# Last expert's weights in halves, and a convolution stage merged with its layer norm

**Trace summary.** The page is one execution under the profiler, slowest core; times in us unless marked ns, Lnnn a source line. Parts: engine busy times, 40 slices in busy tenths (PEclk is TensorE's granted clock), DMA queues, the critical chain, the costliest instruction groups (busy, mean ns, idle before and its releaser), DMA issues. The chain is left out here.

```text
span 1054.2 us, 18744 instructions
## 1 busy us (share of the span) xinstructions
PE 910.0 (86%) x7258; PEld 664.7 (63%) x7258; DVE 413.8 (39%) x951; ACT 284.7 (27%) x591; POOL 274.2 (26%) x424
## 2 busy tenths in 40 slices
PE   7999999966998888884899999679869988897885
PEld 6988888954555555552787878269645555554553
DVE  5266784274111111112768786753551111111114
ACT  6355672131121111111521111352411111111103
POOL 1810000014432343211234343220133432342110
PEclk9999999997998999998689999989969999999998
DMA  7522112686999999995734452426859999999956
GB/s 235 179 44 51 42 42 73 248 353 249 412 415 417 418 412 415 420 421 191 217 84 125 121 132 73 96 63 241 358 205 388 414 416 418 417 416 419 420 224 254
DMA packets 111700, 277.70 MB, mean 263 GB/s; under 512 B 34888, under 2 KB 73112, under 8 KB 86986
## 3 DMA queue, kind: packets, MB, share of 16 engines
q1 hardware_dynamic: 96054, 253.74, 63.1%
q0 software_dynamic: 11424, 17.87, 4.7%
q10 hardware_dynamic: 4132, 4.86, 1.9%
HBM read 266.25 MB, written 27.45 MB: 279 GB/s over the span
## 5 line engine op out<-in xcount | busy, mean ns | idle before, releaser
L1988 DVE COPY areaB<-ps 128x512 f32<-128x512 f32 x66 | 45.6, 692 | 359.4 <-PE ps L1971 359.4
L1954 PE MATMUL ps<-ring,areaB 128*64 128x256 f32 x640 | 153.7, 396 | 26.7 <-issue 24.5
L1955 PE MATMUL ps<-ring,areaB 128*64 128x256 f32 x640 | 154.2, 397 | 0.0
L2000 POOL DMA_INDIRECT pair_rows<-areaB,idx x66 | 67.6, 1024 | 266.7 <-DVE areaB L1988 256.7
L1954 PEld LDWEIGHTS ps<-ring,areaB 128*64 128x64 f32 x640 | 87.8, 142 | 69.1 <-issue 29.3
L1979 ACT ACTIVATE v_rows<-ps 128x256 f32<-128x256 f32 x66 | 25.3, 383 | 274.5 <-PE ps L1955 274.5
L1055 PE MATMUL ps<-conv_x_high,pw_halves 128*128 128x272 f32 x512 | 89.7, 296 | 1.6 <-DVE areaS L1259 1.6
L1955 PEld LDWEIGHTS ps<-ring,areaB 128*64 128x64 f32 x640 | 87.9, 142 | 0.0
L1995 POOL DMA_INDIRECT areaC<-h_rows,idx x66 | 68.7, 1040 | 56.1 <-issue 45.7
L1976 ACT ACTIVATE areaB<-ps 128x512 f32<-128x512 f32 x66 | 39.4, 597 | 149.0 <-PE ps L1946 149.0
L1971 PE MATMUL ps<-ring,areaB 128*64 128x512 f32 x320 | 76.1, 593 | 1.6 <-DVE areaB L1985 1.6
(11 more groups left out here) (360 smaller groups left out, 1814.4 us busy)
## 6 DMA issues: line engine op xcount, KB each, us to landing
ring<-in_w_gate SPq DMA_DIRECT2D x40, 1024.0 KB, 25.3
ring<-in_w_up SPq DMA_DIRECT2D x40, 1024.0 KB, 28.0
ring<-in_w_down SPq DMA_DIRECT2D x40, 1024.0 KB, 26.9
areaA<-in_w_gate SPq DMA_DIRECT2D x12, 1024.0 KB, 21.0
areaA<-in_w_up SPq DMA_DIRECT2D x12, 1024.0 KB, 25.3
wring<-in_w_down SPq DMA_DIRECT2D x12, 1024.0 KB, 21.9
h_T<-in_w_gate SPq DMA_DIRECT2D x12, 1024.0 KB, 22.9
h_T<-in_w_up SPq DMA_DIRECT2D x12, 1024.0 KB, 25.2
```

The source lines that it names most:

```text
L1954: pe.matmul(ps[0:CAP, 2 + odd, 0:F], rows, ring_gate(ws)[:, k, :], start=(k == 0), stop=(k == KT - 1))
L1955: mm = pe.matmul(ps[CAP:P, 2 + odd, 0:F], rows, ring_up(ws)[:, k, :], start=(k == 0), stop=(k == KT - 1))
L1988: return v.tensor_copy(rows_out[:, s, :], ps[:, 5 + odd, :])
L2000: return gp.indirect_dma_start(pair_half_rows, bass.IndirectOffsetOnAxis(idx[:, RING + s:RING + 1 + s], 0), rows_out[:, s, :], None, bound ...
```

**Old kernel.**

| what | before |
|---|---|
| device time, median of 3 runs | 1061.65 us (1059.97 to 1063.12) |
| the profiled execution's own time | 1056.0 us |
| its span | 1054.2 us, 18744 instructions |
| TensorE matmul busy | 910.0 us (86%) |
| VectorE / ScalarE / GpSimd busy | 413.8 / 284.7 / 274.2 us |
| mean granted TensorE clock | 0.942 of full speed |
| DMA | 277.70 MB, mean 263 GB/s; 412 to 420 GB/s in the later slices of both expert stages |

**Reference program.**

```python
# the mixer of layer 1 (conv_module)
a = h @ w_pw1 + b_pw1                                   # 1024 -> 2048
u = a[..., :D_CONV] * sigmoid(a[..., D_CONV:])          # GLU
ext = concat([hist, u], axis=1)
c = depthwise_conv(ext, w_dw, width 31) + b_dw
c = silu(layer_norm(c, ln_g, ln_b))                     # over the 1024 channels, centred variance
y = c @ w_pw2 + b_pw2
return y, ext[:, -30:]
# the experts of each layer: top group of 4, then the top 2 of its 8 experts
hid = silu(h @ w_gate[e]) * (h @ w_up[e])               # 1024 -> 256
out += combine[:, e] * (hid @ w_down[e])                # 256 -> 1024
```

**Modification.** The layer norm of layer 1 no longer has a stage of its own: its work is done in the block of the convolution, without the barrier and the clear of semaphores between them (the clear moves to GpSimd at the start of the routing stage). After four blocks ("EARLY") the mean so far is taken as a shift; blocks are shifted into `h_T` on GpSimd, squared on ScalarE and added together on GpSimd while later blocks are still convolved; only the last block is shifted on VectorE and squared behind the convolution. The variance is formed as the mean of the shifted squares less the square of the shifted mean. The mean is subtracted from a block just before that block is scaled. The turning of the tail rows, the first weight loads of the second projection and their splits move ahead of the last block's taps, and six matmuls whose result nobody reads stand in the gaps of TensorE. Of the last position in the expert ring, gate and up are moved in two halves of the contraction each, and TensorE waits for either half on its own.

```diff
@@ conv_stage, TensorE
                         pe.wait_ge(conv_done, k + 1)
                         pe.wait_ge(seg_step, 7 * (k + 1))
+                        if k == EARLY:
+                            pe.wait_ge(shift_ready, 1)
+                            pe.wait_ge(squares_gathered, 1)
+                            for c in range(2):
+                                pe.matmul(sum_banks[:, c, :], shift_back, shift[0:1, c * TH:(c + 1) * TH], start=True, stop=False)
...
                     sums(KT - 2)
+                    ln.turn_tail(pe)
                     taps(KT - 1)
-                    sums(KT - 1)
+                    ln.tensor(pe, lambda: sums(KT - 1))
@@ conv_stage, ScalarE
+                    def square_away(k):
+                        act.wait_ge(shifted_done, k + 1)
+                        nc.scalar.activation(away[:, k, :], away[:, k, :], ACT.Square).then_inc(shift_squared, 1)
...
+                        else:
+                            ln.first_high(act)
                         load_quads(act, k, (2, 3))
+                        if k == EARLY + 1:
+                            act.wait_ge(summed, 2)
+                            nc.scalar.activation(half(shift), sum_banks, ACT.Copy, scale=-1.0 / (EARLY * P)).then_inc(shift_ready, 1)
+                        if k == EARLY + 2:
+                            for j in range(EARLY + 1):
+                                square_away(j)
+                    square_away(EARLY + 1)
+                    ln.scalar(act, lambda: square_away(KT - 2))
@@ conv_stage, VectorE
                         if k == KT - 1:
+                            v.wait_ge(u_done, 2 * KT)
+                            ln.keep_fresh(v)
+                            ln.cols.low(v, 0, 0)
                             finish(k - 1)
                         taps(k)
...
                     finish(KT - 1)
+                    v.wait_ge(conv_done, KT)
+                    v.wait_ge(seg_step, 7 * KT)
+                    ln.vector(v)
@@ conv_stage, GpSimd
+                    def shift_away(k):
+                        gp.wait_ge(shift_ready, 1)
+                        gp.wait_ge(conv_done, k + 1)
+                        gp.wait_ge(seg_step, 7 * k + 7)
+                        gp.tensor_tensor(away[:, k, :], c_T[:, k, :], shift, ALU.add).then_inc(shifted_done, 1)
...
+                    def gather_squares(a, b):
+                        gp.wait_ge(shift_squared, b + 1)
+                        gathering.wait()
+                        gathering.done(gp.tensor_tensor(away[:, a, :], away[:, a, :], away[:, b, :], ALU.add))
...
                         samples(k)
+                        if k == EARLY + 1:
+                            for j in range(EARLY):
+                                shift_away(j)
+                        if k == EARLY + 2:
+                            shift_away(EARLY)
+                            gather_squares(0, 1)
+                            gather_squares(2, 3)
+                            gather_squares(0, 2)
+                            shift_away(EARLY + 1)
+                            gather_squares(0, EARLY)
+                    shift_away(KT - 2)
+                    for j in range(EARLY + 1, KT - 1):
+                        gather_squares(0, j)
@@ layernorm_project_stage, TensorE
-                    for k in range(KT):
-                        pe.wait_ge(ln_squared, k + 1)
                         for c in range(2):
-                            mm = pe.matmul(ps[64 * c:64 * c + 64, 4, 0:TH], ones[:, 0:64], ln_sq[:, k % 2, c * TH:(c + 1) * TH],
-                                           start=(k == 0), stop=(k == KT - 1))
-                        mm.then_inc(ln_summed, 1)
...
+                    def keep_warm():
+                        for _ in range(3):
+                            pe.matmul(ps[:, 3, :], ident[:, :], x_T[:, 0, 0:512], start=True, stop=True)
+
+                    pe.wait_ge(u_kept, 2)
+                    pe.wait_ge(squares_gathered, self.GATHERED)
+                    square_sums(away[:, 0, :], True)
+                    last_sums().then_inc(ln_summed, 1)
+                    pe.wait_ge(ln_squared, 1)
+                    square_sums(far_last, False).then_inc(ln_summed, 1)
+                    keep_warm()
                     pe.wait_ge(inverted, 1)
                     for c in range(2):
                         mm = pe.matmul(rstd_wide[:, c, :], ones[64 * c:64 * c + 1, :], rstd_rows[64 * c:64 * c + 1, :], start=True, stop=True)
                     mm.then_inc(spread, 1)
+                    keep_warm()
@@ layernorm_project_stage, VectorE
+                    step.done(v.tensor_tensor(far_last, c_T[:, KT - 1, :], shift, ALU.add))
+                    cols.low(v, 1, 0)
+                    v.wait_ge(ln_summed, 1)
+                    for c in range(2):
+                        at = slice(64 * c, 64 * c + 64)
+                        step.done(v.scalar_tensor_tensor(far_mean[at], mean_sums[at, c, :], 1.0 / D, shift[at, c * TH:(c + 1) * TH],
+                                                         ALU.mult, ALU.add))
+                    step.wait()
+                    step.link(v.tensor_tensor(far_mean, far_mean, far_mean, ALU.mult))
+                    v.wait_ge(ln_summed, 2)
+                    step.link(v.scalar_tensor_tensor(rstd_rows, squares, 1.0 / D, far_mean, ALU.mult, ALU.subtract))
+                    step.done(v.tensor_scalar(rstd_rows, rstd_rows, 0.0, None, ALU.max))
+                    centre(0)
                     v.wait_ge(rooted, 1)
                     v.reciprocal(rstd_rows, rstd_rows).then_inc(inverted, 1)
-                    for s in range(2):
-                        cols.low(v, s, 0)
+                    centre(1)
                     v.wait_ge(spread, 1)
-                    v.wait_ge(centred, KT)
 
                     for k in range(KT + 2):
                         if k < KT:
+                            if k > 1:
+                                centre(k)
+                            v.wait_ge(centred, k + 1)
                             v.tensor_tensor(half(c_T[:, k, :]), half(c_T[:, k, :]), rstd_wide, ALU.mult).then_inc(scaled, 1)
@@ expert_stage
                 for k in range(KT):
+                    if halves_landed and k % (KT // 2) == 0:
+                        pe.wait_ge(halves_landed[k // (KT // 2)], 32)
                     rows = rows_T[:, s, k % 4, (k // 4) * CAP:(k // 4 + 1) * CAP]
...
+                            for a in range(2):
+                                ks = slice(a * KT // 2, (a + 1) * KT // 2)
+                                for dst, w in ((ring_gate, w_gate), (ring_up, w_up)):
+                                    src = w[l, ds(expert, 1)].rearrange("e (p k) f -> p (e k) f", p=P)[:, ks, :]
+                                    sp.dma_start(dst(position % RING)[:, ks, :], src).then_inc(last_half_landed[a], 16)
```

More of the change, by code:

```diff
@@ L187, in columns, with first_columns @@
             return w.rearrange("(k p) n -> p k n", p=P)[:, :, ds(at, P)]
-        def first_columns(sp, name, w, at):
-            columns_landed[name] = [nc.alloc_semaphore(f"{name}_weights_landed{s}") for s in range(2)]
+        def first_columns(sp, name, w, at, landed=None):
+            columns_landed[name] = landed or [nc.alloc_semaphore(f"{name}_weights_landed{s}") for s in range(2)]
             for s in range(2):
@@ L1081, in conv_stage @@
             rooted, inverted = sem("mix1_rooted"), sem("mix1_inverted")
+            shift_ready, shifted_done, shift_squared = sem("conv_shift_ready"), sem("conv_shifted"), sem("conv_shift_squared")
+            squares_gathered = sem("conv_squares_gathered")
             state_turned, hist_copied, hist_ready = sem("state_turned"), sem("hist_copied"), sem("hist_ready")
@@ L1092, in conv_stage @@
             sum_banks = ps[:, 6:8, 0:TH]
+            EARLY = 4
+            away = h_T
+            shift, shift_back = h_T[:, KT - 1, :], areaS[0:1, 1888:1888 + P]
+            ln = layernorm_project_stage(1, cols, squares_gathered, away, shift)
             col = lambda k, n: chan[:, k, n:n + 1]
@@ L1115, in _ @@
                             sp.wait_ge(hist_ready, 1)
+                        if k == KT - 1:
+                            for i in range(2):
+                                sp.wait_ge(cols.ready[i], KT)
+                            first_columns(sp, "w_pw2", w_pw2[0], (0, P), columns_landed["w_pw2"])
                         load_quads(sp, k, (0, 1))
-                    for i in range(2):
-                        sp.wait_ge(cols.ready[i], KT)
-                    first_columns(sp, "w_pw2", w_pw2[0], (0, P))
                     sp.wait_ge(stored, 16)
+                    ln.sync(sp)
                 @block.tensor
@@ L1170, in sums @@
                         pe.wait_ge(seg_step, 7 * (k + 1))
-                        for c in range(2):
-                            pe.matmul(sum_banks[:, c, :], ones[:, :], c_T[:, k, c * TH:(c + 1) * TH],
```

(120 more changed lines are left out.)

**Outcome.** New time over old: 0.988, so faster.

The changed kernel takes 1047.88 us (median of 4, 1047.81 to 1048.00), the kernel before 1060.81 us beside it (median of 4, 1059.06 to 1063.12): a ratio of 0.988, 95% interval 0.9846 to 0.9913, so 12.9 us less by the medians (12.7 by the ratio). The span of the profiled execution went from 1054.2 to 1046.1 us, only 8.1 less: the profiled execution of the kernel before, 1056.0 us, was shorter than each of its timed ones. Both the change and this difference have to be explained.

A forecast was written before the change was run, and what follows sets the result against it. A serial chain between engines, from the convolution to the second projection, was taken to bound the kernel where the change acts. 6.8 + 1.2 + 1.0 + 1.8 - 0.5 = 10.3 us less gave 1051.3 us, between 1047.5 and 1055.5.

The forecast's parts named there:

- TensorE only waits there: Between the convolution's end (672.4 us) and the second projection (691.8): TensorE idles, so shortening this serial chain moves everything behind it.
- The 6.8 us less to the spread of the reciprocal: From the convolution's last addition to the spread: about 6.7 us would stand where 13.5 stood.
- The 1.2 us less behind the spread: Behind the spread: VectorE's two weight splits, ending at 688.0 against 686.8, no longer hold up the scaling, 1.2 us less.
- The 1 us back from the slow start of the projection: Projection's start: four matmuls took 1.11 us until 696.7, later 0.66; a shorter, partly filled gap returns 1 us.
- That centring between scalings makes VectorE the pacer, but barely slower: Scaling ahead of the second projection: centring alternates with scaling, making VectorE the pacer, barely slower than TensorE.
- I expect the gain to be carried to the end: Behind the chain: its progress releases the expert weights that fill the DMA queues, so the gain lasts to the end.
- The 1.8 us from the halves of the last expert: Last expert: halves let it start within the wait of 1.98 us, worth about 1.8.
- The rival: Convolution: 20 new shifts, squares and additions hold up the taps, costing 13.8 us, making 1065; chance of slower 0.04.
- 0.5 was counted: Pair of one-row matmuls: cost put at up to 0.9 us, with 0.5 subtracted in the sum.

**Why the prediction was right, and where it was short.**

The prediction said 1051.3 us, 10.3 less than before, between 1047.5 and 1055.5. Measured were 1047.88, 12.9 less: right in direction and in its main mechanism, and close to the lower end of the range. That the total came so near is in part luck. Counted from the convolution's first taps to the end, where all terms of the sum lie, the two traces differ by 7.4 us and not by 10.3: 8.3 in the chain, 1.9 in the first pass and 1.6 by the halves are gained, and 1.0 in the convolution, 1.6 in the second pass and 1.7 behind the last expert are lost (rounded). The rest of the 12.9 lies ahead of that, where of the change only the halves act, and is explained in part only (below).

In what follows the chain is what stands between the convolution's last addition and the second projection, the spread is the pair of matmuls in it that copies the reciprocal to all partitions, and the first pass is the projection's first 96 matmuls.

- **The main cause is the shorter chain between the convolution's last addition and the second projection.** It took 19.4 us before and takes 11.1 now. With this part of the change and without the halves (the last expert's weights moved whole) the kernel takes 1052.65 us, 0.9927 of before (0.9902 to 0.9953), 7.7 us less by that ratio. With a barrier put back the spread came 3.4 us later and the kernel took 1051.22 us, 3.3 more.
- **"TensorE only waits there"** was not so: in these 19.4 us before, TensorE was busy for 9.0, with the tail rows and the sums of the squares. The chain could be shortened all the same, because that work was moved ahead or became smaller. With all the squares put back, whose sums keep TensorE busy in the chain, no slow stretch followed in either pass.
- **The 6.8 us less to the spread of the reciprocal** were 7.0 (13.5 to 6.5). Two things made most of it. With all squares put back behind the convolution the spread came 10.6 us behind it (and the kernel took 1049.51 us), so the early squares are 4.1 of the 7.0. With a barrier of all engines put back the reciprocal ended 2.0 us later. The remaining 0.9 comes with what moved ahead, the load of the root's table (below) among it; it was not taken apart.
- **The 1.2 us less behind the spread, because VectorE's two weight splits no longer hold up the scaling,** were 1.3 (5.9 to 4.6).
- **The 1 us back from the slow start of the projection** was 1.9 in the first pass (14.41 to 12.55 us), and 1.6 was lost again in what follows (75.5 to 77.1 us to the first expert), where a slow stretch stands that wasn't there before. Without the six matmuls that fill TensorE's gaps the first pass takes 14.3 us again, the stretch behind it 75.6, and the kernel 1048.88: what they buy in one place they nearly lose in the next.
- **That centring between scalings makes VectorE the pacer, but barely slower**: the feared cost didn't come, but VectorE isn't the pacer. In the first pass after the change TensorE is busy for 12.52 of 12.60 us and VectorE for 8.89.
- **"I expect the gain to be carried to the end"** held for the stream of the expert weights: from the first expert to the last gate and up it took 237.2 us before and 237.3 with the shorter chain and whole transfers. Around it 1.6 us were lost in the second pass, as said, and 1.7 behind the last expert (35.2 to 36.9 us), which the sum hadn't. There, too, TensorE's clock stands at the lower level for a part (0.79 granted over 8 us, 1.00 before). It does so in the traces of the changed kernel and of its five variants, whole transfers or halves, and in neither trace of the unchanged kernel; no run tells why.
- **The 1.8 us from the halves of the last expert** are the term that was too small. In layer 1 it was 1.6 (237.2 to 235.6 us from the first expert to the last gate and up). But the stage is run for both layers, and the prediction counted one. Alone in the kernel before, the halves saved 4.7 us (ratio 0.9956, 0.9934 to 0.9978). In layer 0 the last expert took 7.7 to 10.7 us with whole transfers in three traces and 6.0 to 7.5 with halves in five: 0.9 to 1.8 less on the average, as the one long execution is left out or counted. That makes 2.5 to 3.4 with layer 1, within the interval, from few traces; what the rest up to 4.7 would be stays open.
- **The two parts together**: by the ratios, 7.7 and 4.7 us make 12.4 of the 12.7 that the change gave. Each of the two is known to 2 or 3 us only (by the medians they are 8.7 and 6.4, which is more than the 12.9 measured), so the sum fits but proves little.
- **The rival**, the new work of GpSimd and ScalarE holding up the taps at 13.8 us, didn't come about: from the convolution's first taps to its last addition it took 120.6 us, before 119.6. That 1.0 us is the pair of one-row matmuls that returns the shift to the sums (`shift_back`), for which 0.5 was counted: it took 1.1 us of TensorE, and in all four traces with it the convolution takes 120.6 us, in all four without it 119.5 to 119.6. GpSimd's last addition of squares ended at 672.1 us, 0.2 behind TensorE's last taps and 0.6 ahead of the convolution's last addition, so it was hidden, with little to spare.

The two profiled executions differ by only 8.1 us. That of the kernel before was one of its shortest, 1056.0 us; a second one of 1061.3 us had the same lengths in all stretches from the convolution's end on, and 5.0 us more ahead of it, which were there by the end of layer 0's last gate and up (482.8 and 488.0 us). Of these, 3.3 were lost by layer 0's second expert, with TensorE at the lower clock, and 2.3 at its last expert. The traces with halves reach the convolution's first taps at 552.1 to 554.6 us, those with whole transfers at 552.9, 552.9 and 557.9. Whether the halves make such long executions rarer isn't shown by so few traces, and alone they don't end them: with them in the kernel before the executions still lie 7.6 us apart.

How the root's table left the chain is seen in ScalarE's timeline of the changed kernel:

```profile
670.05 1.28 ACT L1579 ACT_TABLE_LOAD   x1
671.34 0.20 ACT L1579 ACTIVATE small<-small 128x1 f32<-128x1 f32 x1
673.57 0.66 ACT L1581 ACTIVATE h_T<-h_T 128x544 f32<-128x544 f32 x1 [2.02 <-DVE h_T L1524]
676.81 0.52 ACT L1583 ACTIVATE areaS<-areaS,small 128x272 f32<-128x272 f32 x1 [2.59 <-DVE areaS L1535]
```

A root of one column, made during the last taps, loads the table; the square and the root behind it need no load. Before, this load of 1.28 us stood between the last square and the root, and about 0.6 of it behind the sums of the squares (they ended at 682.87 us, the root began at 683.45). The Trainium skill, "ScalarE: Activation LUTs", section "What ACT_TABLE_LOAD costs", gives about 1283 ns for the load, and the trace agrees. With the drain that the page adds it would be about 2.66 us for a switch; here the next instruction starts 0.01 us behind the load.

**What to carry to other kernels.**

Where one engine's work waits for a chain through four others, look for what of that chain can be done on partial data earlier, on engines that idle there, and for loads, splits and copies that merely stand in line; then read from the trace how much of it arrives at the end, since a busier or idler TensorE shifts its slow stretches. Split the last transfer of a stream along the contraction of its consumer, and count what a change in shared code gives once for every place where that code runs. Before a gain is explained from two traces, see where the profiled executions lie among the timed ones.

**What the runs showed of the hardware that was not expected.**

Matmuls that only fill gaps can stand in the way: at the lower clock (0.57 granted) three of them took 4.87 us instead of 2.84 and held up the one that mattered by about 1.3 us, in the kernel with the barrier put back. And the level isn't the same in each execution: the last expert of layer 0 ran at 0.38 us a matmul in one execution of the unchanged kernel and for a part at 0.63 in another, behind waits of 2.60 and 3.23 us. The Trainium skill, "TensorE: Matmul & The Clock Gate", section "What's actually happening", says that the number of slow matmuls at a kernel's start differs from run to run; these traces show such a difference in its middle.

GpSimd and VectorE were both slower where they ran side by side. In the changed kernel a weight split on VectorE stood beside GpSimd's products for the samples; VectorE's row, then GpSimd's for the block before, which had no such neighbour, and for this one:

```profile
660.79 1.70 DVE L1033 TENSOR_TENSOR w_halves_C<-wring,w_halves_C 128x1024 fp32r<-128x1024 f32 x1
```

```profile
645.04 2.58 POOL L1358 TENSOR_TENSOR areaS<-areaB,chan 128x248 f32<-128x248 f32 x4
...
660.62 3.65 POOL L1358 TENSOR_TENSOR areaS<-areaB,chan 128x248 f32<-128x248 f32 x4 [0.93 <-DVE areaB L1297]
```

The split took 1.70 us instead of 1.22, and the products 3.65 instead of 2.58. The traces of the other four kernels with this split show 1.70 and 3.65 to 3.66 too, and the kernel before with halves alone, where no split stands there, 2.56 for the products. It cost nothing here: with all squares put back the split and the products were just as slow, and the convolution took the 119.6 us of the kernel before.
